# Last gate table stored by ScalarE, first expert window without output products, keys split once, norm weights signalled alone, and a projection in two parts, in a one-core encoder layer

**Trace summary.** How to read it: one execution, slowest core, us unless ns; L and a number is a source line. 1 busy time by engine, 2 the same in 40 slices (tenths; PEclk the granted TensorE clock), 3 DMA queues, 4 the chain that set the end, 5 groups by cost and what they waited for, 6 DMA issues and landing times.

```text
span 3235.5 us, 49441 instructions
## 1 busy us (share of the span) xinstructions
PE 3007.7 (93%) x18107; PEld 2623.2 (81%) x18107; DVE 2656.3 (82%) x4990; ACT 902.1 (28%) x1364; POOL 988.3 (31%) x824
## 2 busy tenths in 40 slices
PE   7999999899992784799999999999999999999998
PEld 5766776687882774799999999999999999999997
DVE  2566565278788994799999999999999999999954
ACT  3223332222221773122222232222222222222222
POOL 0000000000000000355455555555555555555500
PEclk9999999999995887899999999999999999999999
DMA  6000015110100467898899889898988989898931
GB/s 226 20 19 26 21 50 175 52 49 30 53 14 1 123 188 249 302 331 312 313 326 325 321 328 336 319 325 316 327 318 322 338 320 322 322 321 321 323 107 66
DMA packets 282900, 692.04 MB, mean 214 GB/s; under 512 B 26664, under 2 KB 111916, under 8 KB 282800
## 3 DMA queue, kind: packets, MB, share of 16 engines
q0 software_dynamic: 112896, 411.09, 36.4%
q1 hardware_dynamic: 167888, 272.60, 23.7%
q10 hardware_dynamic: 2016, 7.34, 0.6%
HBM read 632.23 MB, written 58.72 MB: 214 GB/s over the span
## 4 chain that ended last, share of the span: by engine, by line
PE 57%; DVE 2%; DMA 1%; issue 1%; ACT 0%; DVEq 0%; PEldq 0%
PE pj L1403 27%; PE ob L1423 27%; PE tr L1393 3%; DMA raw<-in_peer_down 1%; DVE xg L1566 1%; DVE xo L1593 0%; DMA xng<-xn_scratch 0%; DVE ring L1559 0%; DVE xo L1688 0%; DVE dt_lo L1571 0%; DVE up_lo L1612 0%; DVE up_hi L1612 0%; DVE up_lo L1581 0%; ACT L1538 0%; ACT L1536 0%
## 5 line engine op out<-in xcount | busy, mean ns | idle before, releaser
L1369 POOL DMA_INDIRECT ring<-in_peer_down,rows x384 | 474.7, 1236 | 836.6 <-issue 410.8
L1369 POOL DMA_INDIRECT ring<-in_peer_up,rows x384 | 480.2, 1250 | 347.9 <-DVE xg L1566 160.7
L1423 PE MATMUL ob<-up_hi,s_hi 128*128 128x512 f32 x1300 | 508.7, 391 | 8.6 <-DVE up_lo L1612 8.3
L1566 DVE SCALAR_TENSOR_TENSOR xg<-ring,weight,xg 128x1024 f32<-128x1024 f32 x384 | 493.3, 1285 | 20.2
L1423 PE MATMUL ob<-up_lo,s_hi 128*128 128x512 f32 x1300 | 507.1, 390 | 0.0
L1423 PE MATMUL ob<-up_hi,s_lo 128*128 128x512 f32 x1300 | 506.7, 390 | 0.0
L1403 PE MATMUL pj<-xt_hi,dt_hi 128*128 128x320 f32 x2048 | 477.7, 314 | 0.0
L1403 PE MATMUL pj<-xt_lo,dt_hi 128*128 128x320 f32 x2048 | 467.0, 309 | 0.0
L1403 PE MATMUL pj<-xt_hi,dt_lo 128*128 128x320 f32 x2048 | 467.0, 309 | 0.0
L1559 DVE SCALAR_TENSOR_TENSOR ring<-ring,xng 128x1024 f32<-128x1024 f32 x384 | 454.4, 1218 | 0.3 <-DMA xng<-xn_scratch 0.3
L1593 DVE TENSOR_TENSOR xo<-ob,xo 128x1024 f32<-128x1024 f32 x325 | 395.1, 1219 | 41.5 <-PE ob L1423 40.8
(11 more groups left out here) (268 smaller groups left out, 3890.6 us busy)
## 6 DMA issues: line engine op xcount, KB each, us to landing
raw<-in_peer_down SPq DMA_DIRECT2D x129, 512.0 KB, 9.5
upr<-in_peer_up SPq DMA_DIRECT2D x128, 512.0 KB, 7.7
gate_scratch<-whole SPq DMA_DIRECT2D x5, 8192.0 KB, 30.3
gw<-gate_scratch SPq DMA_DIRECT2D x128, 320.0 KB, 6.1
weights<-in_w_in SPq DMA_DIRECT2D x7, 2048.0 KB, 15.0
weights<-in_peer_wq SPq DMA_DIRECT2D x4, 2048.0 KB, 8.0
ring<-in_peer_down,rows POOLq DMA_INDIRECT x384, 7.2
ring<-in_peer_up,rows POOLq DMA_INDIRECT x384, 7.2
```

Of the source, the lines that this page charges most:

```text
L1369: nc.gpsimd.indirect_dma_start(buf[:, :], None, table, bass.IndirectOffsetOnAxis(ap=index, axis=0)).then_inc(arrived, 16)
L1423: last = mm(OB[(par + tb) % 2][:, d], a[turn][j][:, tok], u[turn][j][:, d], start=(n == 0), stop=(n == 5))
L1566: V.scalar_tensor_tensor(xg[:, :], slot, weight[:, k:k + 1], xg[:, :], ALU.mult, ALU.add).then_inc(read.sem, 1)
```

**Timings so far.**

- median of 3 runs: 3236.99 us (3234.08 to 3237.68)
- profiled execution, its time and its span: 3237.34 us, 3235.5 us
- TensorE matmul (PE) busy: 3007.7 us, 93%
- VectorE (DVE) busy: 2656.3 us, 82%
- ScalarE (ACT) busy: 902.1 us, 28%
- GpSimd (POOL) busy: 988.3 us, 31%
- mean granted TensorE clock, of full speed: 0.967
- chain that ended last: PE 57% (pj 27%, ob 27%)

**Computes.**

```python
h = rms_norm(x, norm1_g); proj = h @ w_in            # nine parts: rq rk rv rg mx mv mo mi mf
y_ret = silu(rg) * head_group_norm(retention(rq, rk, rv), ret_norm_g)
y_m = sigmoid(mo) * (head_group_norm(mlstm(mq, mk, mv, i_pre, log_f), m_norm_g) + m_skip * c)
x = x + concatenate([y_ret, y_m]) @ w_out
xn = rms_norm(x, norm2_g)
q = (xn @ wq).reshape(t, 8, 2, 128)
s_top, i_top = top_k(einsum('thpd,hpnd->thpn', q, keys), 16)
best, flat = top_k(all 256 sums of two of s_top, 16)
expert, gates = i1 * 128 + i2, softmax(best)         # 8 heads x 16 experts of 16384 per token
u, vv = down[expert], up[expert]                     # rows of 1024 values
x = x + einsum('te,ted->td', gates * gelu(einsum('td,ted->te', xn, u)), vv)
out = rms_norm(x, final_g)
```

**Change tried.** Five edits: (1) the first norm's weights have a signal of their own; (2) the mix stage's last projection is split in 12 and 4 steps of 16, with the transposes of G between them; (3) the pair stage splits all keys into their two digits once, ahead of its loop, and no longer for each 64 pairs, and it drops a spare buffer; (4) the last gate table is stored from ScalarE's queue; (5) the first expert window has no output products, no cleared buffers and no gathered rows, the rows move one window later, and GpSimd waits for `kept` before its first gather.

```diff
-        SMALL, TABLES, LATE = 11, 3, 3
+        SMALL, TABLES, LATE = 10, 3, 3
...
-                sp.dma_start(g1[:, :], io["norm1_g"].rearrange("(k p) -> p k", p=P)).then_inc(loaded["small"], 16)
+                sp.dma_start(g1[:, :], io["norm1_g"].rearrange("(k p) -> p k", p=P)).then_inc(loaded["g1"], 16)
...
-            act.wait_ge(loaded["small"], 16 * SMALL)
+            act.wait_ge(loaded["g1"], 16)
...
                 if not front:
-                    first_outputs()
+                    first_outputs(range(0, 12))
                 if tail:
                     pe.wait_ge(e["g_done"], b)
                     for h in range(2 * H):
                         last = tp(hv(TR0 if h < H else TR1)[:, h % H, :], G[:, h, :], ident[:, :])
                     last.then_inc(e["yT_ready"], 1)
+                if not front:
+                    first_outputs(range(12, 16))
...
-            def first_outputs():
+            def first_outputs(steps):
...
-                for n, bk in enumerate((P0, P1)):
-                    for k in range(KC):
-                        mm(bk[:, :], ahead["yT"][:, k, :], w_out[:, k, n * W:(n + 1) * W], start=(k == 0),
-                           stop=(k == KC - 1))
+                for n, k in (divmod(step, KC) for step in steps):
+                    mm((P0, P1)[n][:, :], ahead["yT"][:, k, :], w_out[:, k, n * W:(n + 1) * W], start=(k == 0),
+                       stop=(k == KC - 1))
...
-        away = [sb(f"away{i}", [P, BY_ACT, P]) for i in range(2)]
         iota = sb("iota2", [P, P])
-        whole_key = sb("whole_key", [P, SPAN], U32)
-        coarse_key = sb("coarse_key", [P, SPAN], U32)
-        digit = sb("digit2", [P, 2, SPAN])
+        upper = sb("upper", [P, blocks * P])
...
+        table = lambda b: g_dram[:, :, b * P:(b + 1) * P].rearrange("a c t -> c a t")
         block = ctx.enter_context(nc.Block())
 
         @block.sync
         def _(sp):
             sp.dma_start(iota[:, :], io["iota"]).then_inc(iota_in, 16)
-            for b in range(blocks):
+            for b in range(blocks - 1):
                 for i in range(DEEP):
                     copied[i].wait(sp, (b + 1) * PER_BLOCK // DEEP)
-                sp.dma_start(g_dram[:, :, b * P:(b + 1) * P].rearrange("a c t -> c a t"),
-                             whole[b % 2][:, :, :]).then_inc(
-                                 stored[b % 2] if b < blocks - 1 else kept, 16)
+                sp.dma_start(table(b), whole[b % 2][:, :, :]).then_inc(stored[b % 2], 16)
...
+            def split_keys(step):
+
+                flat = lambda t: t[:, 0:blocks, :].rearrange("p b t -> p (b t)").bitcast(U32)
+                whole_key, coarse_key = flat(first[0]), flat(first[1])
+                step(V.tensor_copy(whole_key, pair_t[:, 0, :]))
+                step(V.tensor_scalar(coarse_key, whole_key, 4, None, ALU.logical_shift_right))
+                step(V.tensor_copy(upper[:, :], coarse_key))
+                step(V.scalar_tensor_tensor(pair_t[:, 0, :], upper[:, :], -float(FINE), pair_t[:, 0, :], ALU.mult,
+                                            ALU.add))
+
             def digits(step, n):
 
                 at = bass.ds(n * SPAN, SPAN)
-                step(V.tensor_copy(whole_key[:, :], pair_t[:, 0, at]))
-                step(V.tensor_scalar(coarse_key[:, :], whole_key[:, :], 4, None, ALU.logical_shift_right))
-                step(V.tensor_copy(digit[:, 0, :], coarse_key[:, :]))
-                step(V.scalar_tensor_tensor(digit[:, 1, :], digit[:, 0, :], -float(FINE), pair_t[:, 0, at], ALU.mult,
-                                            ALU.add))
-                for hot_digit, i, width in ((coarse, 0, COARSE), (fine, 1, FINE)):
+                for hot_digit, digit, width in ((coarse, upper[:, at], COARSE), (fine, pair_t[:, 0, at], FINE)):
                     last = V.tensor_tensor(hot_digit[:, :, :],
                                            iota[:, 0:width].unsqueeze(1).broadcast_to([P, SPAN, width]),
-                                           digit[:, i, :].unsqueeze(2).broadcast_to([P, SPAN, width]), ALU.is_equal)
+                                           digit.unsqueeze(2).broadcast_to([P, SPAN, width]), ALU.is_equal)
                 step(last)
                 step(V.tensor_tensor(coarse[:, :, :], coarse[:, :, :],
                                      pair_t[:, 2, at].unsqueeze(2).broadcast_to([P, SPAN, COARSE]), ALU.mult))
 
+            split_keys(Chain(dve, dve_step))
...
+                dve.wait_ge(hot[1], (n + 1) * (PER_SPAN // 2))
...
-                    last = A.activation(away[q % 2][:, k, :], iota[:, :], ACT.Abs, bias=pair_t[:, 1, at], scale=-1.0)
+                    last = A.activation(other[q][:, k, :], iota[:, :], ACT.Abs, bias=pair_t[:, 1, at], scale=-1.0)
                 step(last)
-                A.activation(other[q][:, :, :], away[q % 2][:, :, :], ACT.Relu, bias=1.0, scale=-1.0).then_inc(
+                A.activation(other[q][:, :, :], other[q][:, :, :], ACT.Relu, bias=1.0, scale=-1.0).then_inc(
                     hot2[q], 1)
...
+            for q in range(DEEP):
+                copied[q].wait(act, blocks * ROUNDS)
+            act.dma_start(table(blocks - 1), whole[last_whole][:, :, :]).then_inc(kept, 16)
...
+            pool.wait_ge(kept, 16)
...
-                    pe.wait_ge(e["cleared"], 8)
                     for j in range(2):
                         slo_done[j].wait(pe, v)
                         uplo_done[j].wait(pe, v)
                 for tb in blocks_of:
-                    adds.wait(pe, v * DENSE + (tb - 1))
+                    adds.wait(pe, v * DENSE + (tb - 1 - DENSE))
...
-            with pe.Fori(0, WINDOWS // 2) as pair:
+
+            def window(w, turn, first=False):
+                turn_down(w, 1, w + 1)
+                activations(w, 0)
+                if not first:
+                    outputs(w, 1 - turn, EARLY)
+                turn_down(w + 1, 0, w + 1)
+                activations(w, 1)
+                if not first:
+                    outputs(w, 1 - turn, LATE)
+
+            window(0, 0, first=True)
+            window(1, 1)
+            with pe.Fori(1, WINDOWS // 2) as pair:
                 for turn in range(2):
-                    w = pair * 2 + turn
-                    turn_down(w, 1, w + 1)
-                    activations(w, 0)
-                    outputs(w, 1 - turn, EARLY)
-                    turn_down(w + 1, 0, w + 1)
-                    activations(w, 1)
-                    outputs(w, 1 - turn, LATE)
+                    window(pair * 2 + turn, turn)
...
+            window(0, 0)
             for body in range(BODIES):
                 for i in range(2 * HALF):
+                    w = 1 + body * (2 * HALF) + i
                     b, first = body // (NH // 4), body % (NH // 4) == 0 and i == 0
                     g = body * 4 + i // HALF * 2 + i % HALF // 3
-                    window(body * (2 * HALF) + i, i % 2, {1: "early", 3: "late"}.get(i % HALF), g,
+                    window(w, w % 2, {1: "early", 3: "late"}.get(i % HALF), g,
...
+                if v == 0:
+                    return
                 if tb == 0:
                     dve.wait_ge(e["xo_in"], 16)
-                dve.wait_ge(e["u_ready"], v * DENSE + (tb + 1))
...
-                if w == 0:
-                    dve.wait_ge(kept, 16)
-                    for j in range(2):
-                        for t in (s_hi[1][j], s_lo[1][j], up_hi[1][j], up_lo[1][j]):
-                            V.memset(t[:, :].bitcast(F32), 0.0).then_inc(e["cleared"], 1)
```

More of the change, by code:

```diff
@@ L166, in mix_stage @@
         e = {n: sem(n) for n in names}
-        loaded = {n: sem("ld_" + n) for n in ("ident", "tables", "late", "small", "mx", "g", "rq", "rk", "rv", "mv",
+        loaded = {n: sem("ld_" + n) for n in ("ident", "tables", "late", "small", "g1", "mx", "g", "rq", "rk", "rv", "mv",
                                               "rg", "mo",
@@ L1309, in expert_stage @@
         names = ("rows_set gelu_g weighed ss_done eps_done ln_done rstd_done out_done fg_in "
-                 "xg_in xng_in xo_in u_ready cleared").split()
+                 "xg_in xng_in xo_in u_ready").split()
         e = {n: sem("x_" + n) for n in names}
@@ L1527, in _ @@
                         load_normed(b + 1)
-            for w in range(BODIES * 2 * HALF, WINDOWS):
-                window(w, w % 2, ended=blocks - 1 if w == BODIES * 2 * HALF else None)
+            for w in range(1 + BODIES * 2 * HALF, WINDOWS):
+                window(w, w % 2, ended=blocks - 1 if w == 1 + BODIES * 2 * HALF else None)
             for t in range(DENSE):
-                adds.wait(act, DENSE * WINDOWS + t + 1)
+                adds.wait(act, DENSE * (WINDOWS - 1) + t + 1)
                 last = A.activation(ring[t][:, :], xo[:, t, :], ACT.Square, accum_out=ssd[:, 0, t:t + 1])
@@ L1589, in add_out @@
             def add_out(v, tb, par):
+                if v == 0:
+                    return
                 if tb == 0:
```

(8 more changed lines are left out.)

**After the run.** Run time went down by 0.89%.

The changed kernel takes 3207.44 us (3205.12 to 3209.77, 4 runs) against 3236.38 us before: a ratio of 0.9911, 95% interval 0.9899 to 0.9923, or 28.9 us faster. The forecast was 54 us faster, 3183 us, with a range of 3172 to 3196; the time lies above that range.

What follows compares the result with a forecast made beforehand. Transfers were taken to bound the kernel from the pair stage's end to the experts' steady run. The gains 39 + 8 + 3.5 + 3.3 = 53.8 us gave 3183 us, range 3172 to 3196.

Steps and rivals of the forecast that it cites:

- the hand-over from the pair stage to the experts: From the pair stage's last copy into the expert stage: letting down rows pass the table's store gives back 39 us.
- the keys: Pair stage: four key operations of 0.94 us leave each of 10 rounds, some 8 us in all.
- the first norm: Mix stage: the first norm waits 5.91 us, about 3.5 us of it behind unrelated small loads, which is saved.
- the last projection: End of the mix stage: moving 4 of 16 steps behind G's transposes brings the stage's end forward by about 3.3 us.
- The first two terms: The forecast gains of 39 us from pair stage to experts and 8 us from key operations in the pair stage.
- Window 1 still needs the gates in ScalarE's order ... so its projection starts near 1308.: Expert stage: gates requested near 1298, landing in about 6 us, then gating, splits and last Gelu; window 1's projection near 1308.
- Both projections of window 0 ... can then run while the table is being stored: Expert stage: with down rows passing the store, window 0's projections, 7 to 10 us each, run during the table's store.
- the down rows passing the store: Start of the expert stage: first down rows no longer sit behind the 8 MB table on SyncE's queue; part of 39 us.
- ScalarE's hold: During the table's store: ScalarE may be held about 35 us issuing the normed tokens' load, yet is free by about 1297.
- Some 8 us in all: Pair stage: gain from four key operations of 0.94 us leaving each of 10 rounds, less new wait and one-time split.
- less the new wait at a round's end: Pair stage: deduction for VectorE's added wait, taken with the one-time split from the key gain, leaving some 8 us.
- The small terms: Mix stage: 3.5 us from the first norm's wait and 3.3 us from splitting the last projection.

**Why the prediction was wrong.**

**The direction was right, the size was not.** The kernel became 28.9 us faster and not 54. The prediction put 39 us on the hand-over from the pair stage to the experts, 8 on the keys, 3.5 on the first norm and 3.3 on the last projection. The first two terms failed.

**The main cause of the measured gain is the work that left window 0 of the expert stage.** With the old expert stage put back and all else changed, the kernel took 3222.61 us against 3207.44; from the last copy of the pair stage to the end that is 1973.8 us against 1957.6, so this edit is worth 16.2 of the 19.2 us gained there. The 8 clears and 60 zero products had stood between the table's arrival and window 1: in that run the table was in memory by 1295.00 and the first zero product waited for the clears until 1310.33. How the gain divides between these and the gathered rows, which left window 0 with them, was not tried. About 2.4 us of the 16.2 belong to holding the gathers back: without GpSimd's wait for the table this stretch took 1960.0 us.

**The step that failed: "Window 1 still needs the gates in ScalarE's order ... so its projection starts near 1308."** That is 49.3 us after the pair stage's last copy, against 88.8 before; it started 68.3 us after it (1316.14, with the last copy's end at 1247.86). The step counted the gates as the last thing awaited. They came in time: asked for at 1282.83, and used by VectorE at 1287.25. What came last was one down-row chunk of 0.5 MB for window 1, whose transposes TensorE has ahead of the second projection of window 0. The wait rows show it: TensorE idle for 34.74 us up to 1305.54. SyncE issued that load at 1285.09, behind its wait for the table, 2.5 MB of residual tokens and the norm weights, into transfer engines that were full (share 1.00, 385 GB/s), where it took 20.4 us. So "Both projections of window 0 ... can then run while the table is being stored" failed too: one ran, up to 1270.80, and the second began at 1307.16. The trace of before did not show this wait. There the same chunk was issued and needed at

```profile
1302.62 0.34 SPq L1328 DMA_DIRECT2D raw<-in_peer_down  x1
...
1330.57 1.03 PE L1393 MATMUL tr<-ident,raw 128*128 128x128 f32 x8
```

and it landed 13.5 us after its issue. TensorE came to it only at 1330.57, after a wait for the clears and the first 24 zero products, all of which the change removes. Taking the clears and products away made the chunk the limit: with the old expert stage put back it landed at 1315.5 and was needed at 1318.80, without a wait.

**The runs bear this out from three sides.** Loading window 1's chunks ahead of the wait for the table gave 3196.66 us. Holding the gathers until the chunk had landed, with the queue's order as it was, gave 3198.84 us, and the chunk was there 13 us after its issue instead of 20.4. And letting the gathers go before the table (3210.76 us) left it at 1306.20 although the gates could be asked for only at 1291.61 and not at 1282.83: the bytes to be moved before it were the same.

**The late chunk is not all of the miss.** The prediction took the earlier start of window 1 as a gain of the same size for the kernel. With window 1's chunks loaded first, the transposes right ahead of its first projection came 48.1 us after the last copy, so that it started about as early as forecast. Yet the time from the last copy to the end fell by 31.1 us (1976.8 to 1945.7) and not 39: the next up rows were then 9.06 us late and the next down rows 5.84 us.

**The part that the prediction put first, the down rows passing the store, is worth 0.7 us.** With the store back on SyncE's queue the kernel took 3208.11 us against 3207.44; TensorE's first transposes came 32.6 us after the last copy instead of 8.8, and it met the late chunk all the same. In the changed kernel the transfer engines are full (share 1.00 to 1.01) from the last copy to 1305.5, so a second queue moves no more bytes. By the Trainium skill's page "DMA: Bandwidth & Descriptors", section "Issuing engines are not separate DMA queues", transfers run on the same 16 engines whichever engine starts them; the two totals agree. The same section calls the time of initiating a transfer usually small relative to the transfer. Behind the 8 MB table it was not: SyncE's next issues took 35.83 us before, ScalarE's next 20.97 us after, and the measurement decides here.

**ScalarE's hold was foreseen (about 35 us; it was 20.97) and did no harm in the changed kernel.** ScalarE was free at 1279.67, before the chunk came, and with the store back on SyncE's queue, where the same issue of ScalarE took 0.43 us, the kernel was no faster. With the chunk loaded early the hold was the limit: TensorE's transposes at 1285.18 waited 12.93 us through ScalarE, held for 22.61 us.

**"Some 8 us in all" for the keys: 1.4 us.** The four operations of 0.94 us did leave each of ten rounds, but a round shortened only from 21.87 to 21.76 us. The new wait for VectorE's own last operation, at the end of the loop's body, leaves 0.76 us idle in each. Moved behind the branch to the head of the next round, the same wait leaves 0.14 us; the round takes 20.87 us, the stage 214.8 us instead of 223.4, and the kernel 3197.98 us. So the mis-sized part was "less the new wait at a round's end": where it stands costs 8.6 us in ten rounds, and the forecast allowed 1.4 us for it and the one-time split together. The split itself cost nothing that shows: the first round began 2.94 us after the issue of `iota`, against 3.24 before. In "Advanced Engine Details and Errata", section "Control Flow Timing", the Trainium skill puts a compare-and-branch at about 108 ns; the measured difference, 0.89 us a round, of which 0.62 show as idle time, is several times that, and which part of the loop's bookkeeping takes the rest was not tried.

**The small terms held within some us, and the clock moved them.** The first norm starts 3.89 us earlier (3.5 forecast). The transposes of G then come 4.90 us earlier in all, not 6.8. TensorE's granted clock was at the low level for a longer part of the stage's end: these rows of the profiles, before and then after, have it (their last three numbers are the granted clock, the share of the transfer engines and GB/s).

```profile
541.00:551.00 10.00, 6.99 (x56) 6.48 (x56) 7.11 (x14) 2.00 (x4) 0.00 (x0) 1.00 0.35 102
551.00:561.00 10.00, 7.51 (x31) 5.40 (x32) 4.82 (x18) 0.00 (x0) 0.00 (x0) 0.83 0.00 1
```

```profile
541.00:551.00 10.00, 6.89 (x47) 6.23 (x47) 5.74 (x11) 1.79 (x3) 0.00 (x0) 0.84 0.00 1
551.00:561.00 10.00, 8.79 (x24) 5.00 (x24) 5.61 (x16) 0.77 (x1) 0.00 (x0) 0.65 0.00 1
```

In the run with the store back on SyncE's queue, where the mix stage is the same, the second stretch was at 0.98, and the stage ended at 574.10, 7.3 us earlier than before. Over the seven profiled executions with this mix stage its end came 4.9 to 7.3 us earlier. The two terms were not run apart.

**4.5 us came from where nothing was changed.** The router stage took 452.5 us before and 448.0 after, so the stages with edits gained 25.5 of the 30.0 us between the two profiled executions. The granted clock of one of its blocks, before and then after:

```profile
635.00:685.00 50.00, 48.46 (x326) 39.28 (x324) 34.46 (x216) 10.68 (x18) 0.53 (x1) 0.97 0.14 43
```

```profile
630.00:680.00 50.00, 47.53 (x331) 39.46 (x332) 36.15 (x220) 11.47 (x19) 0.53 (x1) 1.00 0.13 43
```

A block at 1.00 takes 49.7 us from transposes to transposes, one at 0.97 takes 51.4. In the six other profiled executions, all with the same router code, the stage took from 447.6 to 452.5 us. Where the mix stage ended between 575.4 and 576.5 (four executions, the changed kernel's with them) it took 447.6 to 448.0 us; where that stage ended between 574.1 and 574.9 (three), and at 581.4 before, 451.1 to 452.5. Whether the end of the mix stage sets which blocks meet the low clock stays open.

**What to carry to other kernels.**

When a change takes work away between two transfers, list every transfer that the next steps need, with its place on its queue and the bytes put ahead of it on all queues, and not only the transfer that is last now. Where the transfer engines are full, the order of the requests counts for more than the queue: here the second queue brought 0.7 us, and two loads put ahead of the wait for the table and of the residuals brought 11.9. Price a wait that an edit must add inside a loop like an operation, and try it behind the branch: here that gave 8.6 us in ten rounds.

**What the runs showed of the hardware that was not expected.**

- An issue behind an 8 MB store of 512-byte runs on the same queue held the issuing engine: 20.97 us for ScalarE's next transfer (22.61 with more row loads beside it, 30.27 with the gathers beside it), while SyncE issued two row loads in 1.54 us during the same store.
- A wait of VectorE for its own last operation, ahead of a loop's branch, left it idle 0.76 us a round; behind the branch, at the head of the next round, 0.14 us.
- The same router code took 447.6 to 452.5 us, with TensorE's granted clock at 1.00 or at 0.97 over whole blocks of 50 us.
